# Three dense stage builders of a flow-matching step: order of the operand splits at a stage's start, and waits per k-tile

**Trace summary.** How to read it: one execution, slowest core, us unless ns; L and a number is a source line. 1 busy time by engine, 2 the same in 40 slices (tenths; PEclk the granted TensorE clock), 3 DMA queues, 4 the chain that set the end, 5 groups by cost and what they waited for, 6 DMA issues and landing times.

```text
span 2932.5 us, 51891 instructions
## 1 busy us (share of the span) xinstructions
PE 2418.8 (82%) x21320; PEld 2233.2 (76%) x21320; DVE 1312.0 (45%) x2292; ACT 900.2 (31%) x1697; POOL 0.2 (0%) x4
## 2 busy tenths in 40 slices
PE   3899579639996659999797699999974869999797
PEld 1899367328884459999797598888864869999796
DVE  2211644375665442222323477777885242221313
ACT  1322222213331132222212356555553132222311
POOL 0000000000000000000000000000000000000000
PEclk7899668569998789999898799999986979999898
DMA  5122415210001212222123133333330212222121
GB/s 201 51 79 72 143 65 178 93 33 7 3 3 52 83 43 66 78 72 79 47 72 101 39 101 98 92 99 93 102 112 22 64 36 72 78 72 77 49 70 55
DMA packets 319411, 216.45 MB, mean 74 GB/s; under 512 B 11640, under 2 KB 304902, under 8 KB 318854
## 3 DMA queue, kind: packets, MB, share of 16 engines
q1 hardware_dynamic: 260944, 179.66, 20.5%
q10 hardware_dynamic: 58294, 34.41, 3.9%
HBM read 205.74 MB, written 8.29 MB: 73 GB/s over the span
## 4 chain that ended last, share of the span: by engine, by line
PE 74%; DVE 18%; ACT 2%; issue 2%; DMA 1%; DVEq 1%; ACTq 1%; SPq 0%
PE bank L271 46%; PE bank L2037 10%; PE bank L1294 2%; DVE rstd L512 1%; DVE wide_low L289 1%; DMA ring<-in_mod_w_dram 1%; PE bank L2072 1%; DVE arena L1507 1%; PE bank L412 1%; ACT arena L491 1%; PE bank L1379 1%; PE bank L2076 1%; DVE ring_low L2126 1%; PE bank L1397 1%; PE bank L1195 1%
## 5 line engine op out<-in xcount | busy, mean ns | idle before, releaser
L271 PE MATMUL bank<-narrow_high,w_split 128*128 128x320 f32 x4096 | 774.6, 311 | 63.0 <-DVE w_split L279 63.0
L271 PEld LDWEIGHTS bank<-narrow_high,w_split 128*128 128x128 f32 x4096 | 648.8, 189 | 64.4 <-issue 64.4
L279 DVE TENSOR_TENSOR w_split<-ring,w_split 128x1024 fp32r<-128x1024 f32 (+1 forms) x192 | 229.3, 1202 | 595.4 <-ACT w_split L276 586.5
L271 PE MATMUL bank<-narrow_low,w_split 128*128 128x320 f32 x2048 | 469.9, 311 | 0.0
L271 PE MATMUL bank<-wide_high,w_split 128*128 128x320 f32 x1920 | 369.9, 315 | 79.4 <-DVE w_split L279 79.4
L276 ACT ACTIVATE w_split<-ring 128x1024 fp32r<-128x1024 f32 (+1 forms) x192 | 198.9, 1041 | 752.8 <-PE bank L271 406.2
L271 PEld LDWEIGHTS bank<-wide_high,w_split 128*128 128x128 f32 x1920 | 309.3, 193 | 81.5 <-issue 81.5
L271 PEld LDWEIGHTS bank<-narrow_low,w_split 128*128 128x128 f32 x2048 | 345.6, 189 | 0.0
L271 PE MATMUL bank<-wide_low,w_split 128*128 128x320 f32 x960 | 223.1, 314 | 0.0
L2037 PE MATMUL bank<-x_high,pair_high 128*128 128x320 f32 x768 | 185.5, 323 | 29.1 <-DVE ring_low L2126 29.0
L1694 DVE TENSOR_TENSOR arena<-arena,bank 128x640 f32 (+1 forms) x44 | 36.1, 821 | 367.7 <-PE bank L271 367.7
(11 more groups left out here) (356 smaller groups left out, 2932.1 us busy)
## 6 DMA issues: line engine op xcount, KB each, us to landing
ring<-in_mod_w_dram SPq DMA_DIRECT2D x96, 512.0 KB, 4.6
ring<-in_ffn_w_in_dram SPq DMA_DIRECT2D x88, 512.0 KB, 3.8
ring<-in_od_w_in_dram SPq DMA_DIRECT2D x48, 512.0 KB, 4.3
arena<-cumulative_decays ACTq DMA_DIRECT2D x80, 256.0 KB, 3.4
ring<-in_ev_w_in_dram SPq DMA_DIRECT2D x32, 512.0 KB, 3.8
ring<-in_ffn_w_out_dram SPq DMA_DIRECT2D x32, 512.0 KB, 3.6
ring<-in_od_w_out_dram SPq DMA_DIRECT2D x16, 512.0 KB, 3.7
ring<-in_ffn_w_out_dram SPq DMA_DIRECT2D x16, 384.0 KB, 3.2
```

The lines of the kernel that those rows point to most:

```text
L271: mm = E.matmul(twin[pr][:, b, :], w_split[:, ws, w, k, :], r(k)[:, b * HT:(b + 1) * HT], start=st and n == 0, stop=en and n == 2)
L279: return V.tensor_tensor(w_split[:, ws, 1, 0:kt], ring[:, s, 0:kt], w_split[:, ws, 0, 0:kt].bitcast(F32), ALU.subtract)
```

**Old kernel.**

- median of 3 runs: 2931.79 us (2928.58 to 2938.04)
- the profiled execution: 2934.3 us, its span 2932.5 us
- TensorE, matmuls: 2418.8 us busy, 82% of the span
- VectorE: 1312.0 us busy, 45%
- ScalarE: 900.2 us busy, 31%
- mean granted clock of TensorE: 0.896
- DMA: 216.45 MB, mean 74 GB/s

**Computes.**

```
def swiglu(h, w_in, w_out):
    gate, up = jnp.split(h @ w_in, 2, axis=-1)
    return (jax.nn.silu(gate) * up) @ w_out

def block(x, mods, nw, fw_in, fw_out, mixer, params, init_state):
    ...
    h = rms_norm(x, nw[0]) * (1 + sc1) + sh1
    out, state = mixer(h, init_state, *params)     # even: h @ w_in ... @ w_out
    x = x + g1 * out
    h = rms_norm(x, nw[1]) * (1 + sc2) + sh2
    x = x + g2 * swiglu(h, fw_in, fw_out)
    return x, state
```

**Change tried.** Three things change in each of the three builders.

- ACT splits the weights of the first unit (`high(0, 0)`, `unit_high(0, 0)`) ahead of the right-hand side, and DVE their low part ahead of its low parts. In `stage_out` the k-tiles of each part of `split` are taken in turn: weights of unit n, then the k-tiles that unit n reads, for the first one, two or three units.
- PE no longer waits for the whole right-hand side. The units that make the first output tile wait for each k-tile as they come to it (`rhs_done`).
- The first turn of each loop is written out ahead of the loop, on PE in all three builders, on ACT and DVE where they had the same loop. The loop runs one turn fewer, with its indices moved on by one turn.

```
@@ -258,7 +258,7 @@
     narrow_high, narrow_low = (lambda k: narrow_high_t[:, k, :]), (lambda k: narrow_low_t[:, k, :])
     wide_high, wide_low = (lambda k: wide_high_t[k][:, :]), (lambda k: wide_low_t[k][:, :])
 
-    def unit_split(ws, pr, kt, high, low, v, low_done, first=True, last=True):
+    def unit_split(ws, pr, kt, high, low, v, low_done, first=True, last=True, rhs_done=None):
 
         pe = eng_of["pe"]
         pe.wait_ge(*low_done)
@@ -266,6 +266,8 @@
             pe.wait_ge(psum_free[pr], v + 1)
         for k in range(kt):
             st, en = first and k == 0, last and k == kt - 1
+            if rhs_done is not None:
+                pe.wait_ge(rhs_done[0], rhs_done[1] + k + 1)
             for n, (w, r) in enumerate(((0, high), (0, low), (1, high))):
                 for b in range(2):
                     mm = E.matmul(twin[pr][:, b, :], w_split[:, ws, w, k, :], r(k)[:, b * HT:(b + 1) * HT],
@@ -279,12 +281,12 @@
         return V.tensor_tensor(w_split[:, ws, 1, 0:kt], ring[:, s, 0:kt], w_split[:, ws, 0, 0:kt].bitcast(F32),
                                ALU.subtract)
 
-    def high_of_rhs(rhs, high, high_s):
-        for k in range(rhs.shape[1]):
+    def high_of_rhs(rhs, high, high_s, ks=None):
+        for k in ks or range(rhs.shape[1]):
             A.activation(high(k), rhs[:, k, :], ACT.Copy).then_inc(high_s, 1)
 
-    def low_of_rhs(dve, rhs, high, low, high_s, low_s, base=0):
-        for k in range(rhs.shape[1]):
+    def low_of_rhs(dve, rhs, high, low, high_s, low_s, base=0, ks=None):
+        for k in ks or range(rhs.shape[1]):
             dve.wait_ge(high_s, base + k + 1)
             V.tensor_tensor(low(k), rhs[:, k, :], high(k).bitcast(F32),
                             ALU.subtract).then_inc(low_s, 1)
@@ -556,10 +558,13 @@
 
         def pe(pe):
             v = v0 // 2
-            pe.wait_ge(hl_s, KD)
-            with pe.Fori(0, NSP) as i:
+            for s in range(4):
+                unit_split(2 + s % 2, s % 2, KD, narrow_high, narrow_low, v + s // 2, (wl_s, s + 1),
+                           rhs_done=(hl_s, 0) if s == 0 else None)
+            with pe.Fori(0, NSP - 1) as i:
                 for s in range(4):
-                    unit_split(2 + s % 2, s % 2, KD, narrow_high, narrow_low, i * 2 + (v + s // 2), (wl_s, i * 4 + (s + 1)))
+                    unit_split(2 + s % 2, s % 2, KD, narrow_high, narrow_low, i * 2 + (v + 2 + s // 2),
+                               (wl_s, i * 4 + (s + 5)))
 
         def act(act):
             q = u0 // 4
@@ -574,9 +579,9 @@
 
                 high(t + (s + 2) // 4, (s + 2) % 4)
 
+            high(0, 0)
             high_of_rhs(h, narrow_high, hh_s)
-            for s in range(2):
-                high(0, s)
+            high(0, 1)
 
             def evac(i, q, s, tile, dst, padded):
                 unit_wait(act, i + q, s)
@@ -617,10 +622,14 @@
                 for c in (slice(0, 1), slice(LATN + 1, LATN + 2), slice(PCTX.stop, PAD)):
                     lv.done(V.memset(buf[:, :, c], 0.0))
             lv.done(V.memset(pb[64:128, 14, :], 0.0))
-            low_of_rhs(dve, h, narrow_high, narrow_low, hh_s, hl_s)
-            with dve.Fori(0, NSP) as i:
+            for s in range(4):
+                dve.wait_ge(wh_s, s + 1)
+                low_of(s, 2 + s % 2).then_inc(wl_s, 1)
+                if s == 0:
+                    low_of_rhs(dve, h, narrow_high, narrow_low, hh_s, hl_s)
+            with dve.Fori(0, NSP - 1) as i:
                 for s in range(4):
-                    dve.wait_ge(wh_s, i * 4 + (s + 1))
+                    dve.wait_ge(wh_s, i * 4 + (s + 5))
                     low_of(s, 2 + s % 2).then_inc(wl_s, 1)
 
         return pe, act, dve, fetches
@@ -1586,6 +1595,8 @@
         k0 = [sum(split[:n]) for n in range(len(split))]
         q_of = lambda i, n: i * (nu // 4) + (u0 // 4 + n // 4)
 
+        parts_of = lambda n: range(k0[n], k0[n] + split[n])
+
         def fetches(sp):
             with sp.Fori(0, nt) as i:
                 for n in range(nu):
@@ -1594,29 +1605,40 @@
                           split[m], P)
 
         def pe(pe):
-            pe.wait_ge(rl_s, r0 + sum(split))
-            with pe.Fori(0, nt) as i:
+            for n in range(nu):
+                o, m = n // len(split), n % len(split)
+                unit_split(2 + n % 2, o % 2, split[m], lambda k, k1=k0[m]: high(k1 + k),
+                           lambda k, k1=k0[m]: low(k1 + k), v0 // 2 + o // 2, (wl_s, w0 + n + 1),
+                           m == 0, m == len(split) - 1, (rl_s, r0 + k0[m]) if o == 0 else None)
+            with pe.Fori(0, nt - 1) as i:
                 for n in range(nu):
                     o, m = n // len(split), n % len(split)
                     unit_split(2 + n % 2, o % 2, split[m], lambda k, k1=k0[m]: high(k1 + k),
-                               lambda k, k1=k0[m]: low(k1 + k), i * (per // 2) + (v0 // 2 + o // 2), (wl_s, i * nu + (w0 + n + 1)),
-                               m == 0, m == len(split) - 1)
+                               lambda k, k1=k0[m]: low(k1 + k), i * (per // 2) + (v0 // 2 + per // 2 + o // 2),
+                               (wl_s, i * nu + (w0 + nu + n + 1)), m == 0, m == len(split) - 1)
 
         def act(act):
-            high_of_rhs(rhs, high, rh_s)
-            with turns(act, nt, []) as i:
+            def unit_high(i, n):
+                act.wait_ge(w_ready[n % 4], q_of(i, n) * 16 + 16)
+                act.wait_ge(unit_done, i * nu + (u0 + 4 + n - 1))
+                high_of(n % 4, 2 + n % 2, split[n % len(split)]).then_inc(wh_s, 1)
+
+            for n in range(nu):
+                unit_high(0, n)
+                if n < len(split):
+                    high_of_rhs(rhs, high, rh_s, parts_of(n))
+            with turns(act, nt - 1, []) as i:
                 for n in range(nu):
-                    act.wait_ge(w_ready[n % 4], q_of(i, n) * 16 + 16)
-                    act.wait_ge(unit_done, i * nu + (u0 + 4 + n - 1))
-                    high_of(n % 4, 2 + n % 2, split[n % len(split)]).then_inc(wh_s, 1)
+                    unit_high(i + 1, n)
 
         def dve(dve):
-            low_of_rhs(dve, rhs, high, low, rh_s, rl_s, r0)
-            with turns(dve, nt, []) as i:
+            def turn(i, first):
                 for n in range(nu + 2):
                     if n < nu:
                         dve.wait_ge(wh_s, i * nu + (w0 + n + 1))
                         low_of(n % 4, 2 + n % 2, split[n % len(split)]).then_inc(wl_s, 1)
+                    if first and n < len(split):
+                        low_of_rhs(dve, rhs, high, low, rh_s, rl_s, r0, parts_of(n))
 
                     o, m = (n - 2) // len(split), (n - 2) % len(split)
                     if n < 2 or m < len(split) - 1:
@@ -1627,6 +1649,10 @@
                         g = mod[:, bass.ds(i * per + (gate_at + o), 1), s:s + 1].rearrange("p o t -> p (o t)")
                         ins = V.scalar_tensor_tensor(xt, twin[o % 2][:, b, c], g, xt, ALU.mult, ALU.add)
                     ins.then_inc(psum_free[o % 2], 1)
+
+            turn(0, True)
+            with turns(dve, nt - 1, []) as i:
+                turn(i + 1, False)
 
         return pe, act, dve, fetches
 
@@ -1649,10 +1675,13 @@
                     fetch(sp, s, i + u0 // 4, wv[:, :, bass.ds(i * (2 * P) + ((s // 2) * P + (s % 2) * FFN), P)], KD, P)
 
         def pe(pe):
-            pe.wait_ge(hl_s, KD)
-            with pe.Fori(0, turns_n) as i:
+            for s in range(4):
+                unit_split(s, s % 2, KD, narrow_high, narrow_low, v0 // 2 + s // 2, (wl_s, s + 1),
+                           rhs_done=(hl_s, 0) if s == 0 else None)
+            with pe.Fori(0, turns_n - 1) as i:
                 for s in range(4):
-                    unit_split(s, s % 2, KD, narrow_high, narrow_low, i * 2 + (v0 // 2 + s // 2), (wl_s, i * 4 + (s + 1)))
+                    unit_split(s, s % 2, KD, narrow_high, narrow_low, i * 2 + (v0 // 2 + 2 + s // 2),
+                               (wl_s, i * 4 + (s + 5)))
 
         def over_turns(eng, turn):
 
@@ -1676,8 +1705,9 @@
                         high(i + 1, 2 * m)
                         high(i + 1, 2 * m + 1)
 
+            high(0, 0)
             high_of_rhs(h, narrow_high, hh_s)
-            for s in range(4):
+            for s in range(1, 4):
                 high(0, s)
             over_turns(act, turn)
 
@@ -1698,8 +1728,9 @@
                         low(i + 1, 2 * m + 1)
 
             dve.sem_inc(f_s, 2)
+            low(0, 0)
             low_of_rhs(dve, h, narrow_high, narrow_low, hh_s, hl_s)
-            for s in range(4):
+            for s in range(1, 4):
                 low(0, s)
             over_turns(dve, turn)
 
```

**Estimate beforehand.** PE, the busiest engine, was taken to lose 142.4 us in thirteen waits for the weights' low part, seven at stage starts. Gains at these starts sum to 60.3 us, all else zero: 2931.8 - 60.3 = 2871.5 us, range 2863 to 2881.

**Effect.** The kernel now needs 2.3% less time.

The changed kernel takes 2865.49 us (median of 4 runs, 2863.38 to 2868.35), the kernel before 2934.91 (4 runs, 2928.58 to 2940.67). The ratio is 0.9765, with a 95% interval of 0.974 to 0.979: 69.4 us won, where 60.3 were forecast. The forecast of 2871.5 is 6.0 us too long, and the range of 2863 to 2881 holds the time. (The forecast started from the median of three runs of the kernel before, 2931.8; the fourth run moved that median up by 3.1, which is a third of the 9.1 us between the two gains.) The profiled span went from 2932.5 to 2861.6 us, by 70.9.

A forecast was written before the change was run, and what follows sets the result against it.

The forecast's parts named there:

- The starts: Seven dense-stage starts: PE to begin about 3.3 us after ACT's first instruction (input projection limited by memsets), winning 60.3 us.
- The sum of seven: Gains: input projection 5.2, output projection 4.8, first SwiGLU matrix 9.4, second 30.2, layer 1's output 10.7; together 60.3 us.
- The chain of one start: Weights' high part with handover 1.2, their low part 1.12, one k-tile's low part 0.84, DVE to PE 0.13: 3.3 us.
- PE's waits: Sign in the changed profile: PE's wait for line 279's low part falls from 142 us to about 80.
- PE keeps running: After a start, DVE delivers k-tiles faster than PE uses them; smallest slack 1.5 us, no idle time within three units.
- Code: Written-out first turns of the loops: taken as zero, with at most 20 us lost to fetching code again.
- upper end: Bound for the longer code: a jump back to code fetched again, 2.90 us, seven times, 20 us; zero taken.
- rival A: Dense loop bodies no longer kept: 26 jumps back at 2.90 us cost 75.4 us, time 2946.9 us; 3%.
- Turn boundaries: Six pauses of PE between turns in `stage_out`, 16 us together; to stay at 2.7 us.
- Clock and scatter: Half-clock stretches after starts and turn pauses: zero taken, 5 us allowed either side; runs reach 3 below, 6 above median.
- B: PE at half clock through the first pass, over 7 us after a start: 51.8 us lost, time 2923.3 us; 4%.
- C: DVE's k-tile split slows to 1.0 us beside PE: 8 to 10 us lost at wide stages, time 2880 us; 7%.

The follow-up runs named there:

- one-wait: Changed kernel with its new order of splits, but one wait of PE for the whole right-hand side instead of one per k-tile: 2932.07 us.
- old-order: Changed kernel with its waits per k-tile, but the whole right-hand side split ahead of the weights again on ACT and DVE: 2923.7 us.
- idle-instruction runs: Idle semaphore increments ahead of PE's first work: 94 in the changed kernel 2874.06 us, 120 in it 2863.63, 162 in the kernel before 2933.5.
- seven other programs: Of ten programs traced, those whose scan body begins at 0.02 or 0.54 to 0.57 of a 256-instruction block; none shows the second wait.

**Why the prediction was right, and where it was not.**

**The starts: right.** The sum of seven was 60.3 us, and the traces show 60.5. The chain of one start was put at 1.2 + 1.12 + 0.84 + 0.13 = 3.3 us and takes 3.29. The input projection was to start by DVE's memsets, 3.6 us after ACT's first row, and does: ACT at 77.44, PE at 81.08. PE's waits were to fall to about 80 us and are 80.8. The one-wait and the old-order experiments show that this gain needs both halves.

**PE keeps running: right.** No idle time in the first three units, 5.6 us at 1.2 GHz, unit 0 done 13.2 us after ACT's start (forecast 11.8 to 13.0, a little later since the half clock ran near its upper end), and DVE at the third unit's weights after 15.2 us (forecast 15.3).

**Code: mis-sized, and with the wrong bounds; the gain is luck.** The step took zero and gave bounds between nothing and a loss of 20 us. The two jumps measured a gain of 4.2 us. It asked what the longer code costs where it stands, and rightly found nothing there. It left out that longer code moves all code behind it on that engine. That the move took the scan from a bad place to a good one was not foreseen; 94 instructions more bring the second wait back. The row that would have led there was in the earlier trace rows: a wait of 1.67 us twenty instructions behind a jump, put down to "issue", which no semaphore and no unit explains. The idle-instruction runs show that it is the place, and the packets show that each such wait ends after the next block of code has landed. That the engine fetches this block late because the first one's rest is so short is argued from the counts, not shown. So the 2.90 us that the upper end and rival A charge for a jump are the price at that place; in the seven other programs a jump costs 0.95 to 1.7 us.

**Turn boundaries: a little off.** They were to stay at 2.7 us; three of six are now 2.36 and one 2.44, 1.2 us in all. These four lie at the end of a written-out turn; the two that stay at 2.69 are jumps back of layer 1's output loop. What a jump adds there is not separated further.

**Clock and scatter: inside the allowance.** About 5 us of the span stay without a term of their own. The dense stages ran 42.3 us at the half clock instead of 45.3, worth 1.4 us. The prediction allowed 5 to each side, and two executions of one kernel differ by 4.9 us in one stretch, where PE's matmuls are the same and the half clock falls otherwise. So none of these 5 us can be put down to the change.

**The rivals.** A, loops fetched again: no dense loop has an idle time that "issue" ends at a jump. The mechanism exists, at the scan alone, and there the change moved it to the good side. The Trainium skill, in the section named above, gives PE 128 KiB for 2048 instructions and also two blocks only; the runs side with the first. The body of 12 units spans four blocks, and its second turn before the change has no packet on that queue and no idle time of this kind; the scan's 2100 instructions don't fit in 2048, and each jump back waits 0.95 to 1.7 us. B, the half clock: 4.2 to 6.1 us after the starts, against 3.4 to 5.9 before, and never the 7 us that would have spoken for it. C, a slow DVE: 820 ns beside PE against 816.

One thing stays open: what sets the half-clock stretches in the recurrent parts. They differ between equal executions, and they make most of the 9 to 10 us of the kernel whose first turns are not written out.

**What to carry to other kernels.**

When several engines feed one in order, the first piece of work should find all its operands at the head of every queue, and its waits must be as fine as that order; either alone was worth nothing at the starts here. After that, look at the short pauses that are left, turn boundaries first: removing 14.9 us of them won 22 us, part of it in the clock. When a change makes code longer, look at every loop behind it on that engine whose body is longer than what the engine keeps, and at the waits that "issue" ends just behind its jump.

**What the runs showed of the hardware.**

- A loop body of 2100 PE instructions waits 0.95 to 1.7 us at each jump back, and another 1.4 to 2.8 us about twenty instructions later when it begins with only some 20 instructions left of its block of 256; with 116 or some 250 left it doesn't. The first wait ends 1.7 to 2.1 us after a 16 KB packet of code has landed, the second 1.3 to 1.8 us after the next one.
- Semaphore increments on PE with nothing else to do follow each other every 0.15 us: 162 of them held PE's first matmul until 26.13 us, and 120 did not delay the input projection (81.34 us against 81.30).
- A pause of 2.4 to 2.7 us between matmuls was followed by 3.4 us at 1.2 GHz in two of the changed kernel's six cases and in none of the other four.
- A wait on PE that is already met can't be seen: 316 of them changed the dense stages' 1360.7 us by 0.5, with the loops' further jumps in it.
